# A new order of the front's token tiles, and the last convolution block's swish made from tanh on three engines

### What does this kernel compute?

```python
h = modulate(rms_norm(x, g_norm1[l]), sh1, sc1)
hc = modulate(rms_norm(ctx, g_norm1[l]), csh1, csc1)
q, k, v, a, g = jnp.split(h @ w_in[l], SPLITS, axis=-1)
k_c, v_c = jnp.split(hc @ w_in[l][:, D_ATTN:3 * D_ATTN], 2, axis=-1)
y_na = neighbourhood_attention(heads(q), heads(k), heads(v), heads(k_c), heads(v_c), key_tok, bias)
y_cv = conformer_conv(a, g, conv_w[l], conv_b[l], ln_g[l], ln_b[l])
x = x + gt1 * (jnp.concatenate([y_na, y_cv], axis=-1) @ w_out[l])

def conformer_conv(a, g, conv_w, conv_b, ln_g, ln_b):
    u = a * jax.nn.sigmoid(g)                  # GLU
    u = depthwise_conv(u, conv_w, conv_b)      # depthwise, width 31, centred
    u = layer_norm(u, ln_g, ln_b)              # over 512 channels
    return jax.nn.silu(u)                      # swish
```

### What was edited?

The groups now stand in the order tiles 0 to 3, 4 to 7, 16 to 18, 8 to 11, 12 to 15, context; `TILES` gives the tile at each place. So blocks 3 and 4 of the convolution both begin after the u of the last group. That group takes two steps of the convolution between two projections, and the pause between the copies of block 3 and its first matmuls is shorter. The last block's swish z*sigmoid(z), with z = g*t + b, is taken as (1 + tanh(z/2)) * z/2: ScalarE the tanh, GpSimd z/2, VectorE the product, the latter at heads 12 to 15.

```diff
...
-GROUPS = [(0, 4), (4, 4), (8, 4), (12, 4), (16, 3)]
+GROUPS = [(0, 4), (4, 4), (16, 3), (8, 4), (12, 4)]
+TILES = [t0 + j for t0, n in GROUPS for j in range(n)]
...
-    return list(range(GROUPS[g][0], GROUPS[g][0] + GROUPS[g][1]))
+    first = sum(n for _, n in GROUPS[:g])
+    return list(range(first, first + GROUPS[g][1]))
...
-            if g >= len(GROUPS) - 1 and conv and conv[0] and conv[0][0] in ("convs", "convt"):
+            if last and conv and conv[0] and conv[0][0] in ("uload", "conv", "convs", "convt"):
...
-                        conv = loads + conv + [None] * max(0, 6 - len(conv))
+                        last = b == NCB - 2
+                        conv = loads + conv + [None] * max(0, (3 if last else 6) - len(conv))
...
+        if 12 <= n < 16:
+            out += [("convz", NCB - 1, n - 12)]
...
-                elif (kind == "convt" and step[1] < NCB - 1) or kind == "convy":
+                elif kind == "convy":
+                    b, c = step[1:]
+                    n = CBLOCKS[b][1]
+                    q.wait_ge(v_ln, tm_done(b, c))
+                    q.wait_ge(v_half, 2)
+                    A.activation(thL[c][:, 0:n], tmL[c][:, 0:n], AF.Tanh, bias=lnbH[:, c:c + 1],
+                                 scale=lngH[:, c:c + 1]).then_inc(a_th, 1)
...
+                    V.tensor_scalar(lngH[:], lngT[:], 0.5, None, ALU.mult).then_inc(v_half, 1)
+                    V.tensor_scalar(lnbH[:], lnbT[:], 0.5, None, ALU.mult).then_inc(v_half, 1)
...
+                elif kind == "convz":
+                    b, c = step[1:]
+                    tok0, n = CBLOCKS[b]
+                    q.wait_ge(a_th, c + 1)
+                    q.wait_ge(g_zl, c + 1)
+                    V.scalar_tensor_tensor(yT[:, 4 + c, tok0:tok0 + n], thL[c][:, 0:n], 1.0, tmL[c][:, 0:n],
+                                           ALU.add, ALU.mult).then_inc(v_yl, 1)
...
+                elif kind == "convy":
+                    b, c = step[1:]
+                    n = CBLOCKS[b][1]
+                    q.wait_ge(a_th, c + 1)
+                    G.tensor_scalar(tmL[c][:, 0:n], tmL[c][:, 0:n], lngH[:, c:c + 1], lnbH[:, c:c + 1],
+                                    ALU.mult, ALU.add).then_inc(g_zl, 1)
...
-                        q.wait_ge(a_yc, 4 * NCB)
+                        q.wait_ge(v_yl, 4)
...
-                    src = x_d[i * 128:(i + 1) * 128, :] if i < NT else ctx_d[(i - NT) * 128:(i - NT + 1) * 128, :]
+                    src = x_d[TILES[i] * 128:(TILES[i] + 1) * 128, :] if i < NT else ctx_d[(i - NT) * 128:(i - NT + 1) * 128, :]
...
```

More of the change, by code:

```diff
@@ L116, in schedule @@
     out += [("turn", 2), ("turn", 3)]
-    conv = []
+    conv, last = [], False
     for g in range(len(GROUPS) + 1):
@@ L324, in build @@
         lnbT = sb(r, "lnbT", [128, 4], F32)
+        lngH = sb(r, "lngH", [128, 4], F32)
+        lnbH = sb(r, "lnbH", [128, 4], F32)
         epsT = sb(r, "epsT", [128, 1], F32)
@@ L367, in build @@
         tmL = [sb(r, f"tmL{i}", [128, CN], F32) for i in range(4)]
+        thL = [sb(r, f"thL{i}", [128, CN], F32) for i in range(4)]
         r = Region(U4_LO, HI)
@@ L442, in build @@
         p_mb, p_rb, a_mb, a_rb = [sem(n) for n in ("p_mb", "p_rb", "a_mb", "a_rb")]
+        a_th, g_zl, v_yl, v_half = [sem(n) for n in ("a_th", "g_zl", "v_yl", "v_half")]
         a_cvb, a_sqb, a_yc, a_ex, a_ssq2, a_std2, a_xn2, a_hh = [
@@ L596, in pe @@
                     t = step[1]
-                    g = group_of(t)
+                    g = group_of(TILES.index(t))
                     j, h = t - GROUPS[g][0], h_buf(g)
@@ L813, in act @@
                     A.copy(dst[:, 0:n], proj_bank(step)[0][:, 0:n]).then_inc(done, 1)
-                elif (kind == "convt" and step[1] < NCB - 1) or kind == "convy":
+                elif kind == "convy":
[5 more added lines that the diff above has]
+                                 scale=lngH[:, c:c + 1]).then_inc(a_th, 1)
+                elif kind == "convt" and step[1] < NCB - 1:
                     b, c = step[1:]
```

### What did one profiled run look like?

One profiled execution on the slowest core, in us unless ns is written; L12 is line 12 of the kernel. 1 busy time (PEld: TensorE's weight loads), 2 busy tenths in 40 slices (PEclk: granted clock), 3 DMA queues, 4 the chain that ended last, 5 costly groups with the idle time before them and its releaser, 6 DMA issues.

```text
span 1003.2 us, 20812 instructions; the slowest of 8 cores (993.1 to 1003.2 us)
## 1 busy us (share of the span) xinstructions
PE 886.7 (88%) x7084; PEld 511.6 (51%) x7084; DVE 686.2 (68%) x1109; ACT 545.4 (54%) x887; POOL 409.0 (41%) x513
## 2 busy tenths in 40 slices
PE   0389999999857878889989999999999999999974
PEld 0234454555537767754544555555555555555442
DVE  4346455555466787655988878877766866866786
ACT  1022334435477878757565545555555555555664
POOL 3012021122012322200018757667666756755774
PEclk9999999999978999999999999999999999999997
DMA  9996142433486968713414315134224213300223
GB/s 172 172 201 165 44 106 71 95 85 59 101 157 83 120 81 100 96 65 120 128 36 63 43 27 77 26 43 59 28 27 64 38 21 45 52 12 1 85 106 147
DMA packets 58727, 80.80 MB, mean 81 GB/s; under 512 B 6145, under 2 KB 43265, under 8 KB 58626
## 3 DMA queue, kind: packets, MB, share of 16 engines
q0 software_dynamic: 42208, 41.76, 29.8%
q1 hardware_dynamic: 16418, 37.73, 12.6%
HBM read 99.38 MB, written 8.39 MB: 107 GB/s over the span
## 4 chain that ended last, share of the span: by engine, by line
PE 70%; DVE 10%; ACT 7%; issue 7%; DMA 3%; POOL 1%; DVEq 0%; ACTq 0%; another core or an unknown queue 0%; POOLq 0%
PE psbig L534 15%; PE psbig L735 13%; PE psbig L742 13%; PE psbig L756 13%; ACT sb_pT L825 5%; PE psbig L661 4%; DMA sb_wmS<-w_mod 3%; PE psbig L703 3%; PE psbig L619 3%; PE psbig L674 2%; DVE sb_xm L1103 1%; DVE sb_gl L1091 1%; PE psbig L575 1%; ACT sb_gl L860 1%; DVE sb_xm L1065 1%
## 5 line engine op out<-in xcount | busy, mean ns | idle before, releaser
L1182 POOL TENSOR_TENSOR sb_vl<-sb_vl,sb_v 128x410 f32<-128x410 f32 (+3 forms) x114 | 128.3, 1125 | 229.6 <-DVE sb_vl L1097 229.2
L735 PE MATMUL psbig<-sb_h2T,sb_wupg 128*128 128x412 bf16 (+3 forms) x912 | 173.9, 335 | 9.2 <-DVE sb_gl L1094 9.2
L742 PE MATMUL psbig<-sb_h2T,sb_wupv 128*128 128x412 bf16 (+3 forms) x912 | 173.2, 334 | 0.0
L756 PE MATMUL psbig<-sb_wdn,sb_hid 128*128 128x512 bf16 x704 | 166.3, 381 | 4.8 <-POOL sb_hid L1189 3.7
L534 PE MATMUL psbig<-sb_hT,sb_win 128*128 128x512 bf16 (+3 forms) x672 | 137.0, 360 | 6.6 <-DVE sb_hT L943 5.3
L1189 POOL TENSOR_TENSOR sb_hid<-sb_sl,sb_vl 128x410 bf16<-128x410 f32 (+3 forms) x114 | 127.4, 1117 | 24.8 <-POOL sb_vl L1182 24.3
L825 ACT ACTIVATE sb_pT<-psbig 128x896 bf16<-128x896 f32 (+1 forms) x136 | 118.3, 903 | 26.3 <-PE psbig L661 23.7
L735 PEld LDWEIGHTS psbig<-sb_h2T,sb_wupg 128*128 128x128 bf16 x912 | 88.7, 99 | 82.4 <-issue 11.2
L860 ACT ACTIVATE sb_gl<-psbig,sb_fcb,sb_fcw 128x410 f32<-128x410 f32 (+3 forms) x114 | 77.1, 677 | 97.8 <-PE psbig L735 97.8
L742 PEld LDWEIGHTS psbig<-sb_h2T,sb_wupv 128*128 128x128 bf16 x912 | 89.0, 99 | 66.0 <-issue 0.9
L1103 DVE TENSOR_TENSOR sb_xm<-psbig,sb_xm 128x1024 f32<-128x1024 f32 x96 | 115.9, 1216 | 3.1 <-PE psbig L756 3.1
(11 more groups left out here) (138 smaller groups left out, 1235.7 us busy)
## 6 DMA issues: line engine op xcount, KB each, us to landing
sb_xt<-x SPq DMA_DIRECT2D x19, 512.0 KB, 5.2
sb_wm<-w_mod POOLq DMA_DIRECT2D x16, 512.0 KB, 8.4
sb_xr<-x SPq DMA_DIRECT2D x16, 512.0 KB, 3.9
out<-sb_xm SPq DMA_DIRECT2D x16, 512.0 KB, 2.7
sb_wdn<-w_down POOLq DMA_DIRECT2D x22, 256.0 KB, 4.6
sb_wupg<-w_up POOLq DMA_DIRECT2D x32, 128.0 KB, 3.2
sb_wupv<-w_up POOLq DMA_DIRECT2D x32, 128.0 KB, 3.1
sb_bst<-btab SPq DMA_DIRECT2D x8, 448.0 KB, 4.8
```

The source lines that it names most:

```text
L735: mm = T.matmul(PS[bg][:, 0:no + 2], wupg[s][:, kc, i * 128:(i + 1) * 128], h2T[:, kc, o0:o0 + no + 2], start=(kc == 0), stop=(kc == 7))
L742: mm = T.matmul(PS[bg + 1][:, 0:no + 2], wupv[s][:, kc, i * 128:(i + 1) * 128], h2T[:, kc, o0:o0 + no + 2], start=(kc == 0), stop=(kc == 7))
L756: mm = T.matmul(PS[b0 + half][:, :], hid[:, i, t * 128:(t + 1) * 128], wdn[s][:, i, half * 512:(half + 1) * 512], start=(i == 0), stop=(i ...
L1182: G.tensor_tensor(vl[k][:, 0:no], vl[k][:, 0:no], v2[k][:, 0:no], ALU.add).then_inc(g_va, 1)
```

### How long did it take before?

| | |
|---|---|
| time, median of 3 runs | 1013.77 us (1011.25 to 1020.96) |
| the profiled execution's own time | 1005.2 us |
| its span, slowest core | 1003.2 us |
| spans of the 8 cores | 993.1 to 1003.2 us |
| TensorE (PE) busy | 886.7 us, 88% |
| VectorE (DVE) busy | 686.2 us, 68% |
| ScalarE (ACT) busy | 545.4 us, 54% |
| GpSimd (POOL) busy | 409.0 us, 41% |
| granted TensorE clock, core 3 | 0.971 of full speed |

### Faster or slower?

Run time went up by 1.8%.

The changed kernel takes 1032.63 us (median of 4 runs, 1031.27 to 1035.31), against 1014.27 us before in the same runs: a ratio of 1.0184, interval 1.0166 to 1.0202, 18.4 us by the medians. A repetition beside the experiments gave 1030.05 against 1009.96 us, 1.0201 (1.0181 to 1.0220). It is slower by 1.8 to 2.0%, where a gain of 1 to 3 us (0.1 to 0.3%) was forecast.

A forecast was written before the change was run, and what follows sets the result against it. TensorE was taken to bound the front, nearly always busy before 240 us. A front loss of about 3 us, a swish gain as large or slightly larger and 1 to 2 us of clock gave a 1 to 3 us gain: 1011 us, range 1004 to 1018.

The forecast's parts named there:

- The sum: Whole kernel: front loses about 3 us, swish gives back as much or slightly more, clock 1 to 2; gain 1 to 3 us.
- The front loses about 3 us: Projections and first convolution blocks: the reorder's savings and added waits together were put at a loss of about 3 us.
- The narrow group's stall: Tiles 16 to 18: block 1's Newton steps, four norms and four turns about 2.5 us; u pieces waiting for copies about 1.5.
- The clock: TensorE's granted clock: a shorter idle was to give back 1 to 2 us.
- Wide matmuls cover the Newton steps of block 3, 2.9 us saved: Block 3's layer norm: wide matmuls hide the Newton steps that delayed a kT cast in the narrow group, 2.9 us saved.
- The wait for block 3's copies: Block 3's first matmuls come 5.2 us after its copies are issued, a copy lands after 5.7: about 3 us of waiting.
- One context step more runs ahead of block 4's sums, 1 us saved: Context stage: one step more before block 4's sums was to save 1 us of TensorE's waiting.
- The swish: Block 4's swish: tanh stays in exp's table, four tanh take 2.4 us instead of 5.2 with table changes; 2.8 us saved.
- The way to the other side: Block 3's copies and the narrow group, with VectorE full, stall TensorE twice as long and lower its clock: 1018 us.
- its three stalls: Front: narrow group's Newton steps, norms and turns about 2.5 us, its u pieces about 1.5, block 3's copies about 3.

### Why was the prediction wrong?

The forecast was 1011 us (1004 to 1018) against a kernel before at 1013.8; the changed kernel took 1032.6 us, 18.4 us above the kernel before in its runs, a ratio of 1.0184.

**The main cause** is the place of the narrow group (tiles 16 to 18). With 128 columns, its gate, value and query projections take about 0.5 us each at full clock. Before, it stood last, with only the two context tiles to prepare; now it covers the norms and transposes of four tiles, the end of block 0 and the sums and Newton steps of block 1. It also has four quarters of a convolution among its steps where it had eight; no run separates that from the added preparation. TensorE waited 10.5 us in it (2.9 us at its old place) and the granted clock there fell from 0.95 to 0.78. When these projections streamed 384 columns instead of 128, about 10 us more of matmuls, the kernel was no slower (1.0167 of the kernel before), the waits were 2.8 us and the clock 1.00, and the group took 40.3 us instead of 42.9 to 45.7: about 13 to 15 us were being lost there. The second cause is the last wide group, which now holds two blocks' beginnings: 7.1 us of waits where a wide group had 0.3. With block 3 begun two projections later they were 3.7 us, and that group and the context took 75.0 us instead of 83.0 to 83.7, though the kernel gained only 3 to 5 us.

- **The sum.** The terms as they were put (2.8 and 2.9 and 1 us saved, 2.5, 1.5 and 3 us lost, 1 to 2 us of clock) add up to a gain of 0.7 to 1.7 us, and not of 1 to 3. That slip is small beside what follows.
- **"The front loses about 3 us" failed.** It loses 21.8 to 25.4 us (182.4 us before, 204.2 and 207.8 in two profiles of the changed kernel, from the first convolution matmul to the first score matmul).
- **The narrow group's stall, put at 2.5 us for the Newton steps, four norms and four turns together and 1.5 us for the u pieces, was the step that broke it.** The Newton steps alone cost 2.4 us. Another 4.5 us of waits for ScalarE's gate, 2.5 for normed tiles and 1.2 for VectorE's first sum came on top, so that norms and turns had no price of their own in the 2.5 us. Load doesn't show it: VectorE was busy 24.7 us and ScalarE 16.2 of the group's 46.1. The forecast should have laid their chain (3.4 us over ScalarE, GpSimd and VectorE, in order) against the steps above it (two of 1.1 us). Spreading the preparation to every third step brought the waits for the gate and the normed tiles from 7.0 to 2.5 us, but 4.1 us of others came in their place. Waiting for the copies of block 1 was minor: VectorE's idle before that write was 0.31 us.
- **The clock was forecast to give back 1 to 2 us, and took 8 to 10.** That is the rise in the busy time of the same matmuls, medians of the cores: 135.4 us before, 145.6 and 143.5 in two profiles of the changed kernel. On core 0 the clock was at half from 150.7 to 164.4 us, behind waits of 1.22 and 1.32 us and with waits of 1.1 to 1.8 us in it, and again from 181.4 to 188.3 us, around a wait of 2.42 us. The page "TensorE: Matmul & The Clock Gate" of the Trainium skill (What's actually happening) says that the array's clock passes through a gate that is set by how busy the array has lately been. By that rule filling the waits with useless columns should restore the clock, and the trace agrees: 0.78 became 1.00.
- **"Wide matmuls cover the Newton steps of block 3, 2.9 us saved" held.** That wait is 0.40 us in the last wide group. But the sums and Newton steps of block 2 now stand between its u projections on VectorE, and TensorE waited 2.3 us for the u pieces, which wasn't foreseen.
- **The wait for block 3's copies was put at 3 us.** Its own figures (seven issues in 3.81 us, 5.7 us to landing, 5.2 us of steps over them) give 4.3. It was 4.05 us, and then 64 matmuls took 5.49 us where the next took 2.96. A term of about 3 was 6.6. What ended the wait were the eight of 16 copies that SyncE issues, in 8.94 us, and not GpSimd's, in 4.41.
- **"One context step more runs ahead of block 4's sums, 1 us saved" failed.** The context stage took 24.1 us instead of 17.6. About 3 us of this are convolution matmuls moved into it, its waits rose from 7.5 to 8.1 us, and the remaining 3 us are the clock, 0.79 instead of 0.95. In the repetition some cores took 21.5 us for this stage at a clock of 0.98 (13.0 us of matmuls) and others 24.1 at 0.79 (16.1 us), with the same wait of 2.5 to 2.6 us in it; what decides between the two isn't shown.
- **The swish was right in mechanism and half as large.** With the swish alone the kernel took 0.9986 of the time before (0.9974 to 0.9998), 1.4 us less (0.2 to 2.6), not 2.8. The two table loads of 1.28 us are gone and the longest wait for an exponential fell from 4.86 to 2.49 us. The page "ScalarE: Activation LUTs" of the Trainium skill (Table sets) lists exp and tanh in one set; the trace agrees, with no load between them. The tanh took as long as the swish did, 2.57 against 2.59 us for four, and not the 2.4 us of the estimate.
- **The way to the other side was named but undersized.** It said that the copies and the narrow group could stall TensorE twice as long and lower its clock, 1018 us. Both happened, and more: its three stalls were about 7 us in the forecast, TensorE's waits grew by 15 us, and the lower clock took 8 to 10 us on top.

Over the whole, with the medians of the cores in the repeated profile: 21.8 us lost in the front, 4.8 us gained in the attention, 1.2 us later at its start, 18.2 us, against 18.9 us in the spans (1019.0 and 1000.1 us). Of the attention's 4.8 us the profile with the swish alone shows 2 us (156.9 to 154.9); the rest isn't isolated.

### What carries over to other kernels?

Before a group of short matmuls is moved, lay the latency of each chain that its steps must cover (here 3.4 us over three engines) against the length of those steps, not the engines' total load against the group's. Short steps belong where little has to be prepared under them. Add to every sum of waits what the clock takes: here 8 to 10 us beside 15 us of waits.

### What did the runs show that was not expected?

- Added matmuls were free: 12 projections with three times the columns cost nothing, because they replaced waits and held the clock at 1.00.
- Two executions of the same kernel, with the same waits in the narrow group (10.5 and 10.4 us), took 45.7 and 42.9 us for it at clocks of 0.78 and 0.84 (medians), and the cores of one execution differ likewise, 42.6 to 46.1 us. An edit's effect of 3 us in such a stage isn't readable from one profile.
- Removing one wait uncovered another: with the preparation spread out, 4.5 us of waits for the gate and the normed tiles went and 4.1 us for VectorE's Newton steps and u pieces came.
